# Hybrid decoder trunk: retention rotation at half 12 in a buffer of its own, decay exponentials after half 7, next norm factors by a TensorE row product

## Chip, cores and metric

One Trainium2 chip, one core. The metric is the device time of one execution in microseconds (us), the median of several runs. The trace is of one profiled execution.

## What is computed

The reference is a decoder trunk of two layers and a final norm, for one sequence of 512 tokens with 1024 channels, in float32.

```python
for l in range(DEPTH):                       # 2
    h = h + token_mixer(rms_norm(h, ln1_g[l]), w_in[l], ...)
    h = h + hier_moe(rms_norm(h, ln2_g[l]), w_group[l], ..., w1[l], w3[l], w2[l])
return rms_norm(h, final_g)

def token_mixer(u, ...):
    p = split_columns(u @ w_in)              # 4 mixers' parts and 4 x 1024 gates
    branches = (gla_mixer(...), swa_mixer(...), moba_mixer(...), retention_mixer(...))
    merged = sum(sigmoid(gate_i) * (branch_i @ w_branch[i]))
    return merged @ w_out
```

The parts that the change touches: the GLA mixer (gated linear attention) takes cumulative sums of log decays in chunks of 64 and multiplies q and k by their exponentials. The retention mixer rotates q and k, `[t1*cos - t2*sin, t1*sin + t2*cos]` over the halves of each head's 32 channels, and multiplies them by fixed decays per position. `rms_norm` multiplies each row by its scale and by a vector g of 1024 factors. `hier_moe` sends each token to 2 of 32 experts (hidden width 256).

## The kernel before, in words

**Stages.** Each layer first norms the rows (`norm_rows`, L1627, with the factors in the tile `g1`, replicated over 128 partitions), transposes them (`norm_transposes`) and computes `u @ w_in`. This is done in 24 "halves" q = 0 to 23 (list `HALVES`): a half is 24 matmuls of 128x512 (L617 to L619), since each operand is split into a high and a low part (`uH`, `uL`, `ringH`, `ringL`) and three products are summed. Halves fill PSUM banks 0 and 1 in turn. Behind a half an engine copies the bank out (ACT: `copy_out`, DVE: likewise) and so frees it for the half after next. Halves 6 and 7 hold retention q and k, copied by ACT to `rT`; 8 and 9 hold GLA q and k.

**Weights of the projection** come in units of 1 MB to a ring of four slots (SP, `fill`), ACT rounds a unit to `ringH` (`split_h`, L1194, 1.9 us), and POOL computes `ringL = raw - ringH` (`split_l`, L1494, 4.6 us). `SPLIT_AT` fixes at which q: unit 6 at q = 8, unit 8 at q = 12, unit 11 at q = 19. Halves 10 to 13 need unit 6.

**The order of the work is written out by hand.** Every engine walks through q = 0 to 23 in its own loop and does at fixed q what belongs there; engines meet only at semaphores. TensorE has the small products of the mixers in `PIECES` behind the halves: `scores(0)` (GLA) after 10, `chunk_kv(0)` after 14, `mix_out(0)` after 16, `out_transposes(0)` after 18, `scores(1)` (retention) after 19, `chunk_kv(1)` after 20, `mix_out(1)` after 21, `out_transposes(1)` after 23. `scores(br)` writes the score products of all heads to the banks A[0] to A[3] (L746) and then transposes `k2T` into A[4] (L753, signal `keys_turned`), for br = 1 after a wait for `mix_low`.

**The rotation** (DVE, `rotate`, L1751) is done at q = 16, behind `head_norm(0)`: two shuffles from `rT` into `bT` and `k2T`, four multiplications with sin and cos, two additions (L1763, L1764), and two multiplications with the decays per position into `bT` and `k2T` (L1766). It waits for its tables and for the copies of halves 6 and 7. The last two signal `rotary_done`; `scores(1)` waits for it (L742). The four tiles `qT`, `kT`, `k2T`, `bT` are shared with the GLA mixer, whose `mix_out(0)` reads `qT`. At q = 18 DVE has `out_low(0)` (L1749), the low halves of the GLA outputs, and signals `mix_low`.

**The decay sums** (DVE, `log_decay`, L1693) signal `decay_sum`. ACT at q = 6 copies half 6 out, waits for `decay_sum`, and computes four exponentials (L1327 to L1331); then it copies half 7 out, and at q = 8 splits unit 6.

**The expert stage** runs 16 pairs of experts. For each pair SP issues 6 MB of weights (`w13_half` L503, L510, `w2_half` L492), each held by the use of the slot that it goes to. TensorE multiplies rows by w1 and w3 (L1046, 32 products), transposes the next pair's rows (L1038), transposes the hidden rows (L1058) and multiplies by w2 (16 products). The last two pairs have w13 in column halves, with a wait for each. ACT: `silu`, copies; DVE: the gate product `hid`, then `out_rows`, which writes `yy`; POOL scatters `yy` to `y_dram` by indirect DMA (signal `y_stored`) and gathers rows. `g1` lies in the same room as `yy`.

**Layer boundary.** When all 14 scatters are stored, SP reads the expert rows back, four reads of 1 MB (`yb`, L580), and between the first and the second broadcasts the next norm's factors from DRAM into `g1` (L582, 512 KB). TensorE sums rows in `combine_last` (L623, L624, L629).

**The start.** TensorE first runs three products of zeros (`keep_warm(WARM, 5)`), waits for `gain_row` (1024 factors in one partition), multiplies it with a row of ones into banks 6 and 7 (L640), runs `keep_warm` again and waits for the constants. ACT copies both banks to `g1` (L1224), DVE norms the first rows. POOL's first wait is for the constants, which hold `nhalf`, the exponent -0.5 of its `pow`.

## Time and profile before

| | us |
|---|---|
| median of 3 runs (lowest, highest) | 1425.19 (1423.49, 1426.88) |
| profiled execution | 1425.45 |
| its span | 1423.5 |
| TensorE (PE) busy | 1347.3, 95% |
| DVE, ACT, POOL busy | 456.6, 451.8, 488.9 |
| mean DMA rate | 232 GB/s |

In the profile, times are microseconds from the span's start unless marked ns. A timeline row has start, length, engine, line, operation, output <- inputs, the number of merged instructions, and in brackets how long the engine had been idle and who released it. PE is TensorE, PEld its weight load, SPq the DMA issues of SyncE. An f32 matmul shows as two records.

### The profile page before, as it was taken

To read this page: it belongs to the slowest core of one execution; us is meant where nothing else is said; L and a number is where in the kernel's file an instruction comes from. 1 tells how busy PE (TensorE), PEld (TensorE's weight loads), DVE (VectorE), ACT (ScalarE), POOL (GpSimd) and SP (SyncE) were. 2 spreads that over 40 slices of the span, in tenths; PEclk is the share of its full clock that TensorE was granted. 3 is DMA by queue.
4 is the path that set the end of the run, shared out by engine and by line. 5 is a ranking of instruction groups with operands and counts; after the bars stand their busy time and mean duration, and the time that the engine had idled before them with its cause. 6 is when DMAs were issued, how large, how long until landed. Compare 5 with 4: busy or idle time off the path is not lost.

```text
span 1423.5 us, 18368 instructions
## 1 busy us (share of the span) xinstructions
PE 1347.3 (95%) x7286; PEld 924.1 (65%) x7286; DVE 456.6 (32%) x987; ACT 451.8 (32%) x836; POOL 488.9 (34%) x239
## 2 busy tenths in 40 slices
PE   8998999999999999888899989999999999988986
PEld 7787777888887533333387877778888874333333
DVE  3316564201333422111334167541103243111124
ACT  5422476322232211111244225772223321111111
POOL 3624532565750111111044343336575401111101
PEclk9999999999999999999999999999999999999999
DMA  7512222234378999999953132213243889999997
GB/s 267 190 60 89 75 75 75 75 111 140 105 257 322 393 416 419 418 420 416 400 197 103 61 106 94 68 50 106 80 164 116 277 333 409 419 420 419 420 413 287
DMA packets 134352, 329.68 MB, mean 232 GB/s; under 512 B 16630, under 2 KB 96646, under 8 KB 111738
## 3 DMA queue, kind: packets, MB, share of 16 engines
q1 hardware_dynamic: 125626, 312.80, 58.6%
q0 software_dynamic: 8640, 15.69, 2.9%
q8 instruction: 59, 0.97, 0.3%
q14 instruction: 27, 0.22, 0.0%
HBM read 310.68 MB, written 33.55 MB: 242 GB/s over the span
## 4 chain that ended last, share of the span: by engine, by line
PE 72%; DMA 10%; DVE 6%; SPq 5%; ACT 4%; issue 2%; POOL 1%; DVEq 0%; POOLq 0%; ACTq 0%
PE ps L617 16%; PE ps L618 15%; PE ps L619 15%; PE ps L1046 13%; DMA w<-in_w 10%; SPq L510 4%; PE ps L842 1%; PE ps L849 1%; PE ps L828 1%; DVE bT L1693 1%; PE ps L1038 1%; SPq L503 1%; DVE kT L1764 1%; SPq L492 1%; POOL ringL L1494 1%
## 5 line engine op out<-in xcount | busy, mean ns | idle before, releaser
L617 PE MATMUL ps<-uH,ringH 128*128 128x512 f32 x688 | 270.8, 394 | 0.0
L618 PE MATMUL ps<-uL,ringH 128*128 128x512 f32 x688 | 268.9, 391 | 0.0
L619 PE MATMUL ps<-uH,ringL 128*128 128x512 f32 x688 | 268.8, 391 | 0.0
L1046 PE MATMUL ps<-w,xT 128*64 128x512 f32 x1024 | 227.9, 596 | 14.0 <-DMA w<-in_w 13.2
L1046 PEld LDWEIGHTS ps<-w,xT 128*64 128x64 f32 x1024 | 77.2, 138 | 159.4 <-issue 152.8
L1494 POOL TENSOR_TENSOR ringL<-raw,ringH 128x2048 fp32r<-128x2048 f32 x28 | 129.6, 4633 | 118.6 <-ACT ringH L1194 118.6
L1046 PE MATMUL ps<-w,hT 128*64 128x512 f32 x512 | 123.4, 626 | 28.4 <-DMA w<-in_w 16.5
L1542 POOL TENSOR_TENSOR ringL<-raw,ringH 128x2048 fp32r<-128x2048 f32 x32 | 147.3, 4603 | 4.6 <-ACT ringH L1350 4.6
L617 PEld LDWEIGHTS ps<-uH,ringH 128*128 128x128 f32 x688 | 130.0, 189 | 28.4 <-issue 1.0
L619 PEld LDWEIGHTS ps<-uH,ringL 128*128 128x128 f32 x688 | 129.9, 189 | 27.2
L618 PEld LDWEIGHTS ps<-uL,ringH 128*128 128x128 f32 x688 | 130.0, 189 | 26.6
L1573 POOL DMA_INDIRECT y_dram<-yy,toks x28 | 28.2, 1009 | 309.7 <-DVE yy L2069 299.1
L1434 ACT ACTIVATE silu<-ps,slot_w 128x256 f32<-128x256 f32 x32 | 15.2, 474 | 332.6 <-PE ps L1046 316.5
L1545 POOL TENSOR_TENSOR merged<-merged,term 128x512 f32<-128x512 f32 x48 | 65.3, 1360 | 128.9 <-DVE term L1871 128.9
L1871 DVE TENSOR_TENSOR term<-sig,ps 128x512 f32<-128x512 f32 x48 | 33.0, 689 | 233.7 <-PE ps L619 173.3
L1354 ACT ACTIVATE sig<-ps 128x512 f32<-128x512 f32 x64 | 38.3, 599 | 219.5 <-PE ps L619 219.3
L1046 PEld LDWEIGHTS ps<-w,hT 128*64 128x64 f32 x512 | 36.9, 143 | 92.5 <-issue 72.3
L1540 POOL TENSOR_TENSOR bL<-braw,bH 128x512 fp32r<-128x512 f32 x32 | 42.2, 1318 | 118.2 <-ACT bH L1347 118.2
L2069 DVE SCALAR_TENSOR_TENSOR yy<-xg,first_choice,ps 128x512 f32<-128x512 f32 x56 | 39.4, 745 | 132.4 <-PE ps L1046 132.4
L2023 DVE SCALAR_TENSOR_TENSOR hid<-silu,slot_w,ps 128x256 f32<-128x256 f32 x32 | 15.4, 481 | 193.4 <-ACT silu L1434 193.4
L617 PE MATMUL ps<-ringH,uH 128*128 128x512 f32 (+1 forms) x192 | 70.4, 367 | 3.3 <-POOL ringL L1494 1.6
L618 PE MATMUL ps<-ringL,uH 128*128 128x512 f32 (+1 forms) x192 | 68.4, 356 | 0.0
(300 smaller groups left out, 1991.4 us busy)
## 6 DMA issues: line engine op xcount, KB each, us to landing
w<-in_w SPq DMA_DIRECT2D x176, 1024.0 KB, 18.3
raw<-in_w_in SPq DMA_DIRECT2D x52, 1024.0 KB, 5.3
w<-in_w SPq DMA_DIRECT2D x32, 512.0 KB, 18.4
raw<-in_w_out SPq DMA_DIRECT2D x8, 1024.0 KB, 5.5
yb<-y_dram SPq DMA_DIRECT2D x8, 1024.0 KB, 16.2
braw<-in_w_branch SPq DMA_DIRECT2D x24, 256.0 KB, 4.5
h_dram<-hs SPq DMA_DIRECT2D x2, 2048.0 KB, 9.1
y_dram<-attT SPq DMA_DIRECT2D x8, 512.0 KB, 10.7
```

Source lines behind the costliest of these rows:

```text
L510: sp.dma_start(w13[s][x][:, m, c * 1024:(c + 1) * 1024], src).then_inc(w13_half_in[p - NP + HALVED][c].h, 16)
L617: mm(o, h, rh, start=first, stop=False)
L618: mm(o, h, rl_, start=False, stop=False)
L619: return mm(o, l, rh, start=False, stop=last)
L1046: ins = mm(o[r], lhs[:, r], rhs[x], start=first, stop=last, skip_group_check=True)
L1354: fn(sig[:, j % 2, :], bank(b), ACT.Sigmoid).then_inc(bank_freed[b].h, 1)
L1494: gp_.tensor_tensor(ringL[:, s, :], raw[:, s, :], ringH[:, s, :].bitcast(f32), ALU.subtract).then_inc(unit_low.h, 1)
L1540: gp_.tensor_tensor(bL[x][:], braw[x][:], bH[x][:].bitcast(f32), ALU.subtract).then_inc(branch_low.h, 1)
L1542: gp_.tensor_tensor(ringL[:, s, :], raw[:, s, :], ringH[:, s, :].bitcast(f32), ALU.subtract).then_inc(unit_low.h, 1)
L1545: gp_.tensor_tensor(merged[:, :, j, :], merged[:, :, j, :], by_tile(term[:, j % 2, :]), ALU.add).then_inc(term_added.h, 1)
L1871: v.tensor_tensor(term[:, j % 2, :], sig[:, j % 2, :], bank(A[5]), ALU.mult).then_inc(term_ready.h, 1)
L2069: last = v.scalar_tensor_tensor(yy[:, cc], xg[p % 3][:, cc], first_choice[:, p:p + 1], bank(A[c]), ALU.mult, ALU.add)
```

## The change

Six edits. (1) `rotate` moves from q = 16 to q = 12 on DVE, waits also for `keys_turned` of the GLA mixer, and works in place in `rT` with the new tile `rS`, in room that the MoBA keys take later; only its last two products go to `bT` and `k2T`, and `scores(1)` reads `rT`. (2) ACT does the four decay exponentials at q = 7, behind the copy of half 7. (3) The norm factors for the next layer (and for the final norm) come as a row of 4 KB into `gain_row`, issued by SP in the weight stream of pair 6; TensorE multiplies it with ones in the last pair, ahead of w13, into banks A[2] and A[3]; ACT copies them to `g1` ahead of the last pair's silu, after all scatters are stored. The broadcast from DRAM is gone. The row of ones is set again by DVE in pair 2. (4) At the start six products of zeros stand in place of three. (5) The first copy of the factors is shared by ACT and DVE. (6) `nhalf` is set by DVE and is no longer in the constants, and POOL's first wait is for it.

```diff
+    rS = sb("rS", [P, 2, S], f32, R_T2 + 4 * KB)
-    cst = small("cst", [P, 544])
+    cst = small("cst", [P, 520]); nhalf = small("nhalf", [P, 16])
-    cdec, nhalf = cst[:, 512:513], cst[:, 520:536]
+    cdec = cst[:, 512:513]
-    g1_in = signal("g1_in", 16); gain_spread = signal("gain_spread", 0)
+    g1_in = signal("g1_in", 16, 16); gain_ready = signal("gain_ready", 2, 2)
...
@@ SyncE, the stream of expert weights @@
             for p in range(2, NP):
+                if p == 6:
+                    hold(sp, list_weights_filled.h, list_weights_filled.at(lay, 1))
+                    sp.dma_start(gain_row, a["c_next_gain"][ds(lay, 1), :]).then_inc(g1_in.h, 16)
...
             for t in range(NT):
                 sp.dma_start(yb[t][:], y_dram[2 * P * t:2 * P * (t + 1), :].rearrange("(p c) n -> p c n", c=2)).then_inc(y_back[t].h, 16)
-                if t == 0:
-                    sp.dma_start(g1[:], a["c_next_gain"][ds(lay, 1), :].partition_broadcast(P)).then_inc(g1_in.h, 16)
...
@@ TensorE @@
+        def spread_gain(b):
+
+            for c in range(2):
+                last = mm(bank(b + c), one_row, gain_row[:, c * 512:(c + 1) * 512], start=True, stop=True)
+            last.then_inc(gain_ready.h, 1)
+
         pe.wait_ge(s_init.h, 3)
-        keep_warm(WARM, 5)
+        keep_warm(2 * WARM, 5)
         pe.wait_ge(g1_in.h, 16)
-        for c in range(2):
-            last = mm(bank(6 + c), one_row, gain_row[:, c * 512:(c + 1) * 512], start=True, stop=True)
-        last.then_inc(gain_spread.h, 1)
+        spread_gain(6)
         keep_warm(WARM, 5)
...
                     pe.wait_ge(rotary_done.h, rotary_done.at(lay, 1))
+                qs, ks = (rT[:, 0, :], rT[:, 1, :]) if br else (qT, kT)
...
-                        last = mm(ps[:, A[h] * 512 + t * P:A[h] * 512 + (t + 1) * P], kT[r, tmc(t)], qT[r, tmc(t)],
+                        last = mm(ps[:, A[h] * 512 + t * P:A[h] * 512 + (t + 1) * P], ks[r, tmc(t)], qs[r, tmc(t)],
...
                     pe.wait_ge(x_copied_d.h, x_copied_d.at(lay, p + 1))
+                if p == LAST:
+                    pe.wait_ge(hidden_ready.h, hidden_ready.at(lay, 3))
+                    pe.wait_ge(g1_in.h, g1_in.at(lay, 16))
+                    spread_gain(A[2])
...
+            hold(pe, gain_ready.h, gain_ready.at(lay, 2))
             before, own = window_range(pe, lay)
...
@@ ScalarE @@
-                act.wait_ge(gain_spread.h, 1)
-                fn(g1[:], ps[:, 6 * 512:8 * 512], ACT.Copy).then_inc(gain_spread.h, 1)
+                act.wait_ge(gain_ready.h, 1)
+                fn(g1[:, 0:512], bank(6), ACT.Copy).then_inc(gain_ready.h, 1)
...
-                if q == 6:
+                if q == 7:
                     act.wait_ge(decay_sum.h, decay_sum.at(lay, 1))
                     fn(qT[:], bT[:], ACT.Exp, scale=1.0 / 16).then_inc(decay_exps.h, 1)
...
+            def next_gain():
+
+                act.wait_ge(gain_ready.h, gain_ready.at(lay, 1))
+                act.wait_ge(y_stored.h, y_stored.at(lay, 16 * NS))
+                fn(g1[:], ps[:, A[2] * 512:A[2] * 512 + 1024], ACT.Copy).then_inc(gain_ready.h, 1)
+
             def pair(p):
+                if p == LAST:
+                    next_gain()
                 act.wait_ge(up_filled.h, up_filled.at(lay, p + 1))
...
@@ GpSimd @@
-        hold(pool, cst_in.h, 32)
+        hold(pool, s_init.h, 1)
...
@@ VectorE @@
         v = nc.vector
+        v.memset(nhalf[:], -0.5)
...
             if lay == t == 0:
-                dve.wait_ge(gain_spread.h, 2)
+                dve.wait_ge(gain_ready.h, 2)
             elif t == 0:
-                dve.wait_ge(g1_in.h, g1_in.at(lay, 16))
+                dve.wait_ge(gain_ready.h, gain_ready.at(lay - 1, 2))
...
         mean_square(0, 0)
+        dve.wait_ge(gain_ready.h, 1)
+        v.tensor_copy(g1[:, 512:1024], bank(7)).then_inc(s_init.h, 1)
+        dve.wait_ge(s_init.h, 4)
         first_rows(0, 0)
...
                     dve.wait_ge(bank_freed[q % 2].h, bank_freed[q % 2].at(lay, q // 2 + 1))
+                dve.wait_ge(keys_turned.h, keys_turned.at(lay, 1))
                 other_half = [(i + DK // 2) % DK for i in range(DK)]
-                v.stream_shuffle(bT[:], rT[:, 0, :], other_half)
-                link(v.stream_shuffle(k2T[:], rT[:, 1, :], other_half))
-                v.tensor_tensor(bT[:], bT[:], sin, ALU.mult)
-                v.tensor_tensor(k2T[:], k2T[:], sin, ALU.mult)
-                v.tensor_tensor(qT[:], rT[:, 0, :], cos, ALU.mult)
-                link(v.tensor_tensor(kT[:], rT[:, 1, :], cos, ALU.mult))
-                v.tensor_tensor(qT[:], qT[:], bT[:], ALU.add)
-                link(v.tensor_tensor(kT[:], kT[:], k2T[:], ALU.add))
-                for dst, src, d in ((bT, qT, qdec), (k2T, kT, kdec)):
+                rq, rk_, oq, ok = rT[:, 0, :], rT[:, 1, :], rS[:, 0, :], rS[:, 1, :]
+                v.stream_shuffle(oq, rq, other_half)
+                link(v.stream_shuffle(ok, rk_, other_half))
+                v.tensor_tensor(oq, oq, sin, ALU.mult)
+                v.tensor_tensor(ok, ok, sin, ALU.mult)
+                v.tensor_tensor(rq, rq, cos, ALU.mult)
+                link(v.tensor_tensor(rk_, rk_, cos, ALU.mult))
+                v.tensor_tensor(rq, rq, oq, ALU.add)
+                link(v.tensor_tensor(rk_, rk_, ok, ALU.add))
+                for dst, src, d in ((bT, rq, qdec), (k2T, rk_, kdec)):
...
-                if q == 16:
+                if q == 12:
                     rotate()
...
             def pair(p):
                 dve.wait_ge(silu_ready.h, silu_ready.at(lay, p + 1))
+                if p == 2:
+                    v.memset(one_row, 1.0)
...
```

Left out are the waits that later passes over further tokens need, a count of one semaphore and the host's table.

## Rows read from the trace of the kernel before

**Rows 1.** The page: its first line, the span

```profile
span 1423.5 us, 18368 instructions
```

**Rows 2.** Waits of TensorE: us, times, longest

```profile
PE ps L1046 <- DMA w<-in_w: 29.7, 15, 4.8
...
PE ps L746 <- DVE k2T L1766: 9.7, 2, 4.9
...
PE ps L617 <- POOL ringL L1494: 1.6, 2, 0.8
```

**Rows 3.** Window: busy PE, PEld, DVE, ACT, POOL (count); clock; DMA; GB/s

```profile
480.00:690.00 210.00, 189.39 (x896) 75.67 (x894) 41.13 (x78) 29.42 (x91) 28.37 (x28) 0.98 1.02 418
```

**Rows 4.** Timeline of TensorE, layer 0: start, us, engine, line, [idle before it]

```profile
130.90 2.09 PE L746 MATMUL ps<-qT,kT 32*128 32x128 f32 x32 [4.87 <-DVE k2T L1766]
```

**Rows 5.** Windows around the stop, both layers, columns as before

```profile
131.00:136.00 5.00, 5.00 (x42) 4.29 (x43) 4.90 (x8) 0.60 (x1) 0.00 (x0) 0.50 0.00 0
136.00:141.00 5.00, 5.00 (x24) 3.85 (x26) 0.00 (x0) 0.00 (x0) 0.00 (x0) 0.89 0.02 3
...
834.00:839.00 5.00, 4.33 (x40) 3.81 (x41) 4.92 (x9) 0.60 (x1) 0.00 (x0) 0.50 0.06 19
839.00:844.00 5.00, 5.00 (x21) 4.07 (x20) 0.75 (x2) 0.00 (x0) 0.00 (x0) 0.87 0.01 3
```

**Rows 6.** Timeline of DVE, layer 0: the rotation and what stands behind it

```profile
120.61 1.44 DVE L1759 TENSOR_TENSOR bT<-bT,tabs 128x512 f32<-128x512 f32 x1
...
124.49 5.02 DVE L1764 TENSOR_TENSOR kT<-kT,k2T 128x512 f32<-128x512 f32 x1
...
130.76 1.28 DVE L1749 TENSOR_TENSOR oL<-ps,oH 128x512 fp32r<-128x512 f32 x2
```

**Rows 7.** Timeline of POOL, layer 0

```profile
80.10 4.59 POOL L1494 TENSOR_TENSOR ringL<-raw,ringH 128x2048 fp32r<-128x2048 f32 x1 [11.07 <-ACT ringH L1194]
...
124.01 4.95 POOL L1494 TENSOR_TENSOR ringL<-raw,ringH 128x2048 fp32r<-128x2048 f32 x1 [2.52 <-ACT ringH L1194]
```

**Rows 8.** Timeline of DVE, layer 0: GLA scores masked, GLA states

```profile
71.51 2.60 DVE L1708 COPY_PREDICATED attT<-cst,ps 128x512 f32<-128x512 uint32 x4 [6.46 <-PE ps L746]
...
94.69 2.18 DVE L1722 SCALAR_TENSOR_TENSOR prev<-prev,dec,ps 128x64 f32<-128x64 f32 x7 [20.52 <-PE ps L766]
```

**Rows 9.** Timeline of ACT, layer 0: the high halves of the GLA outputs

```profile
120.94 1.09 ACT L1264 ACTIVATE oH<-ps 128x512 fp32r<-128x512 f32 x2
```

**Rows 10.** Timelines, layer 0: ACT copies retention k, TensorE begins half 10

```profile
57.31 0.58 ACT L1201 ACTIVATE rT<-ps 128x512 f32<-128x512 f32 x1
...
64.52 0.50 PE L617 MATMUL ps<-ringH,uH 128*128 128x512 f32 x1 [0.79 <-POOL ringL L1494]
```

**Rows 11.** Timelines of TensorE and ACT at the start

```profile
1.25 1.65 PE L634 MATMUL ps<-lgT 128*128 128x128 f32 x6 [1.25 <-DVE windows L1623]
4.52 3.77 PE L640 MATMUL ps<-slot_of,rows_of 1*128 1x512 f32 x4 [1.62 <-DMA slot_of<-in_ln_g]
...
10.82 1.94 PE L654 MATMUL ps<-cst,ut 128*128 128x128 f32 x8 [0.95 <-DVE ut L1627]
...
20.29 1.04 PE L654 MATMUL ps<-cst,ut 128*128 128x128 f32 x8
...
8.33 1.02 ACT L1224 ACTIVATE g<-ps 128x1024 f32<-128x1024 f32 x1 [2.86 <-PE ps L640]
```

**Rows 12.** Timeline of TensorE: last pairs, row sums at L629

```profile
688.47 3.65 PE L1046 MATMUL ps<-w,xT 128*64 128x512 f32 x16 [1.36 <-DMA w<-in_w]
...
711.86 1.88 PE L629 MATMUL ps<-yb,cst 128*128 128x512 f32 x4
...
1388.62 3.65 PE L1046 MATMUL ps<-w,xT 128*64 128x512 f32 x16 [1.77 <-DMA w<-in_w]
```

**Rows 13.** DMA issues: median us from issue to landing

```profile
w<-in_w SPq DMA_DIRECT2D x176, 1024.0 KB, 18.3
...
y_dram<-yy,toks POOLq DMA_INDIRECT x28, 8.0
```

More of the change, by code:

```diff
@@ L1519, in head_scale @@
                 hold(pool, mix_means.h, mix_means.at(lay, br + 1))
-                gp_.tensor_tensor(hrs[:].rearrange("p h t -> p (h t)"), hms[:], nhalf, ALU.pow).then_inc(mix_scales.h, 1)
+                gp_.tensor_tensor(hrs[:].rearrange("p h t -> p (h t)"), hms[:], nhalf[:], ALU.pow).then_inc(mix_scales.h, 1)
             for q in range(NH):
@@ L1675, in _ @@
                 v.tensor_scalar(nsink[:], sink[:], -1.0, None, ALU.mult).then_inc(s_init.h, 1)
-                dve.wait_ge(s_init.h, 4)
+                dve.wait_ge(s_init.h, 5)
             def bank_full(q):
@@ L1755, in rotate @@
                     dve.wait_ge(bank_freed[q % 2].h, bank_freed[q % 2].at(lay, q // 2 + 1))
+                dve.wait_ge(keys_turned.h, keys_turned.at(lay, 1))
                 other_half = [(i + DK // 2) % DK for i in range(DK)]
-                v.stream_shuffle(bT[:], rT[:, 0, :], other_half)
-                link(v.stream_shuffle(k2T[:], rT[:, 1, :], other_half))
-                v.tensor_tensor(bT[:], bT[:], sin, ALU.mult)
-                v.tensor_tensor(k2T[:], k2T[:], sin, ALU.mult)
-                v.tensor_tensor(qT[:], rT[:, 0, :], cos, ALU.mult)
-                link(v.tensor_tensor(kT[:], rT[:, 1, :], cos, ALU.mult))
-                v.tensor_tensor(qT[:], qT[:], bT[:], ALU.add)
-                link(v.tensor_tensor(kT[:], kT[:], k2T[:], ALU.add))
-                for dst, src, d in ((bT, qT, qdec), (k2T, kT, kdec)):
-                    last = v.tensor_tensor(dst[:].rearrange("p (t i) -> p t i", t=NT), src[:].rearrange("p (t i) -> p t i", t=NT),
+                rq, rk_, oq, ok = rT[:, 0, :], rT[:, 1, :], rS[:, 0, :], rS[:, 1, :]
[8 more added lines that the diff above has]
+                for dst, src, d in ((bT, rq, qdec), (k2T, rk_, kdec)):
+                    last = v.tensor_tensor(dst[:].rearrange("p (t i) -> p t i", t=NT), src.rearrange("p (t i) -> p t i", t=NT),
                                            d.rearrange("p (o i) -> p o i", o=1).broadcast_to([P, NT, P]), ALU.mult)
@@ L2110, in window_lists @@
                 hold(dve, y_back[0].h, y_back[0].at(lay, 16))
+                hold(dve, gain_ready.h, gain_ready.at(lay, 1))
                 chain(v.tensor_scalar(code_kept, code_kept, -float(CAP), None, ALU.add))
@@ L2200, in tables @@
     cdec = np.exp(P * log_gamma)[head][:, None]
-    small = np.zeros((P, 544), f)
+    small = np.zeros((P, 520), f)
     small[:, 0:128], small[:, 128:384], small[:, 384:512] = ident, wmask, gmask
     small[:, 512:513] = cdec
-    small[:, 520:536] = -0.5
     half = DK // 2
```

## Prediction

> **What bounds the kernel now.** I read the page first: the profiled execution spans 1423.5 us [rows 1], took 1425.45 us with what lies around the span, and stands 0.26 us above the median of 1425.19. Then the table of waits of TensorE, since it is busy 95% of the span: the question is which of its few idle stretches the change touches. It waited 29.7 us in 15 places for expert weights, 9.7 us in two places at L746 for DVE's k2T, and 1.6 us in two at L617 for POOL's ringL [rows 2]. The first belongs to the expert stage, where the loads run at full rate: DMA share 1.02 and 418 GB/s from 480 to 690 [rows 3]. There an edit on an engine is worth something only if the stream of weights starts earlier or ends earlier. That stream is released by TensorE's own progress (L492, L510 and the holds ahead of them), so whatever TensorE gains before 450 us moves the stream too.
>
> The second wait is the rotation. TensorE reaches the retention scores after half 19 and stands 4.87 us before L746, on its way through half 20 and everything behind it [rows 4]. After the stop the array ran at its lower level, 1.2 GHz: the granted clock was 0.50 from 131 to 136 and still 0.89 over 136 to 141; in layer 1 it was 0.50 from 834 to 839 and 0.87 to 844 [rows 5]. Just before each of these stretches it had stood still.
>
> Why is the rotation late? DVE does it behind the norm of the GLA heads (q = 16), and two of its steps take the place of the work itself: 5.02 us for a 128x512 addition at L1764, and 1.44 for a multiplication at L1759, where two 128x512 subtractions at L1749 took 1.28 together [rows 6]. POOL was busy with ringL from 124.01 to 128.96 [rows 7]; the DVE addition, which reads two SBUF operands, ended 0.5 us after that. So DVE was held by POOL.
>
> **The change, part by part.** (1) *Rotation at q = 12.* It needs the retention q and k (copied out by 57.9 us [rows 10]) and, because bT and k2T are rewritten, the transposes of the GLA keys. The last DVE work before it, the masking of GLA scores, ran from 71.51 to 74.1, and DVE was then idle 20.52 us, up to L1722 at 94.69 [rows 8]. Two shuffles and eight 128x512 operations took 11.65 us (119.17 to 130.8); without the excess of L1764 (5.02 - 0.64) and L1759 (1.44 - 0.64) they are 6.5 us. They start at 74.1 and end at 80.6. POOL's next ringL starts at 80.10 [rows 7]: if DVE's last multiplication is held behind it, it ends near 84.7 + 0.7, still 9 us before DVE's next work. What is late next at L746? The GLA outputs' low halves (out_low, L1749), for the transposes behind the scores. They stood behind the rotation at 130.76 [rows 6]; now DVE takes them when ACT's copies (from 120.94, 1.09 us [rows 9]) end at 122.0, so they are done by 123.3, three microseconds before half 19 ends at 126.0 (4.87 us before 130.90). The readers of the banks that scores(1) overwrites are done before out_transposes(0), which stands ahead of half 19. So the wait goes whole: 2 x 4.87, the 9.7 us of [rows 2].
> The clock comes back with it, as nothing stops TensorE there. What it costs now, from the granted clock: layer 0, (1 - 0.50) x 5.0 + (1 - 0.89) x 5 = 3.05; layer 1, 4.33 us of busy time x 0.50 + 0.13 x 5 = 2.8 [rows 5]. Together 5.9 us. Rotation: -15.6. Bounds: at the small end -9.7, if the clock falls there all the same; -16.5 if both dips cost 3.4 each, half of the 6.8 us that a dip at 0.50 lasts at the most by these rows.
>
> (2) *Decay sums, ACT.* Today ACT stands at q = 6 for the scan, and copies retention k out only after it: 0.58 us from 57.31, between the four exponentials and the ringH of unit 6, from which POOL makes its ringL. TensorE waits 0.79 us for POOL there [rows 10]; the two layers together make the 1.6 us of [rows 2]. With the copy taken when half 7 ends, at 52.8, while ACT would be idle, ringH, ringL and TensorE come 0.5 us earlier; then TensorE is limited by the same chain with 0.3 us left. Two layers: -1.0. Bounds 0 and -1.6. DVE's bank copies and half 9 did not wait and do not.
>
> (3) *Start.* The first norm factors go out by two products of one row (L640, 3.77 us), a copy of both banks by ACT (1.02 us), and DVE's norm stands behind it [rows 11]. Halved over ACT and DVE, the copy takes 0.6 on ACT (a 128x512 copy took 0.58 us [rows 10]) and 0.7 on DVE, plus a short self-wait: -0.3. The warming products (three in 1.65 us from 1.25 [rows 11]) become six and end at 4.6, where the row products began at 4.52: +0.1. POOL's root no longer waits for the constants, but it was not the last thing that the norm waited for. Sum -0.2, bounds +0.1 and (a warm start, below) -1.8.
>
> (4) *Later norm factors.* Removed: a 512 KB broadcast from DRAM in each layer, between the first and the second 1 MB read of the expert rows. At 418 GB/s it holds the DMA engines 1.25 us. But TensorE did not wait for any of these reads at L629, and at the end POOL's sum of rows runs beside the token products; I take 0, bounds 0 and -0.4. Added: a 4 KB row (one issue on SP within a stream that has its queue full: 0), a memset on DVE in pair 2, between silu and the gate product, 0.17 us at most before TensorE's transposes of the hidden rows, in a stage whose end the loads set: 0, bound +0.3 for both layers. Two one-row products on TensorE in the last pair: at full clock a 128x512 f32 product takes 0.94 us (four records in 1.88 [rows 12]), so 1.9. Layer 1: TensorE waited 1.77 us for the first half of w13 just there (1388.62), and 1.36 more before the second: 0.0. Layer 0: its wait before the second half was 1.36 and before the first 0.27 [rows 12], so 1.9 - 1.63 = +0.3. ACT's copy of 1.02 us waits for this and for the scatters of the expert rows; ACT's next work, silu, stands behind both halves (688.47 + 3.65, so at 692.2), seven microseconds after the products: 0.
>
> Sum: -15.6 - 1.0 - 0.2 + 0.3 = -16.5. From 1425.45 this gives 1408.95, and against the median, 0.26 lower, **1408.7**.
>
> **A rule weighed against a row.** The eight transposes at 10.82 took 1.94 us; at 20.29 the like took 1.04 [rows 11]. So TensorE ran the start at its lower level, 1.2 GHz, and was at the higher one, 2.4 GHz, only after the work that began at 10.82. Earlier it had been busy from 1.25 to 2.90 and stopped up to 4.52. The added warming products close just this gap. By my sum that does nothing. The Trainium skill (TensorE: Matmul & The Clock Gate, "What's actually happening") has it that the throttled state is the default and that activity releases it; by that the row products could already run at full rate. That is the first rival.
>
> **The rivals.** *A. The start is warm.* L640 then takes 1.9 instead of 3.77 us. The factors are ready at 6.5, the norm ends at 8.5; but the constants and the first half unit, and what ACT and DVE make of it, follow no sooner, so I let half 0 start 1.6 us earlier than in my sum, not 1.9. Time 1408.7 - 1.6 = 1407.1. For: the work ahead of L640 would be without a gap. Against: the array was still slow at 10.82, after the row products and more warming.
> *B. Another wait takes the rotation's place.* If out_low or the swq copies are held by POOL's ringL (124.01 to 128.96 [rows 7]), TensorE stops 2.5 us in place of 4.87, and the clock falls all the same for half the time: half of 15.6 stays. Time 1408.7 + 7.8 = 1416.5. For: POOL runs then. Against: these DVE steps read PSUM, and such steps (L1708, four in 2.60 [rows 8]) kept their 0.65.
> *C. The weights hide it.* If the stream from 450 us on did not start earlier, both layers would end with it as before, whatever is gained ahead of it: 1425.2 less nothing, 1425. Against: its holds are TensorE's own products.
> *D. Slower.* ACT's factor copy stands before silu of the last pair and waits for the last scatter. It is issued at 673.0 in layer 0, and scatters landed after 8.0 us in the median [rows 13]; silu comes at 692.2. If its landing took more than 692.2 - 673.0 - 1.0 = 18.2 us, ACT would hold up the last pair, and from 18.2 + 8.2 = 26.4 us on, 8.2 being what a layer gains, the kernel is slower. At 32 us: 13.8 for each layer, 1408.7 + 27.6 = 1436. Against: even the weights, in the same full queues, landed in 18.3 [rows 13].
>
> **How the numbers follow.** About 0.2% (2.85 us) is what a measurement of this kernel can tell from no change. Forecast 0.50, A 0.36, B 0.07, C 0.04, D 0.03. Forecast and A together hold most; with their terms' bounds (clock loss 4 to 6.8 us in all, the decay term from 0 to 1.6, the boundary from -0.4 to +0.6) and with the spread of 3.4 us of the runs shown they reach from 1404.0 to 1412.5. B, C and D, 0.14 together, stay outside. Faster 0.93, same 0.04, slower 0.03.
>
> **What would show it.** TensorE's wait before the retention scores (L746 before) gone in both layers and the granted clock 1.00 from 120 to 141; DVE's rotation at 74 to 81 without a 5 us addition; TensorE's wait before half 10 at 0.3 instead of 0.79; the second half of w13 in layer 0 starting 0.1 to 0.4 us after its data. It is wrong if a wait of over 1 us stands at the transposes behind scores(1), if the time between half 19 and half 22 still holds a stretch at 0.50, if the row products at the start (L640 before) take 1.9 us (then A), or if the expert stage starts 8 us earlier but ends at the old time (C).

## Result and profile after

After the change the kernel takes 1413.09 us (median of 4 runs, 1411.23 to 1413.93) against 1424.34 us measured beside it: ratio 0.9917, interval 0.9899 to 0.9936. It is faster, by 11.3 us. The prediction was 1408.7, and its range, which ended at 1412.5, does not hold the median. The profiled execution took 1411.23, the lowest of the four. The page and the waits of TensorE (line waited for: total us, times, longest):

```profile
span 1409.4 us, 18412 instructions
...
PE 1347.3 (96%) x7300; PEld 923.0 (65%) x7300; DVE 453.7 (32%) x991; ACT 453.4 (32%) x838; POOL 489.1 (35%) x239
```

```profile
PE ps L1053 <- DMA w<-in_w: 24.2, 10, 4.4
...
PE ps L625 <- issue: 6.5, 2, 4.4
...
PE ps L619 <- POOL ringL L1514: 0.7, 2, 0.4
```

TensorE is busy for as long as before, 1347.3 us; what went is idle time. Against [rows 2] the wait for DVE's k2T is gone from the table, the wait for ringL has gone from 1.6 to 0.7, and the one for weights from 29.7 to 24.2. New near the top is a line that the prediction never looked at: 6.5 us in front of the row sums at L625, with "issue" as releaser, that is, with nothing in the profile to wait for.

**The rotation.** Timeline of TensorE, DVE and ACT in layer 0, answering to [rows 4, 6, 8, 10]:

```profile
123.71 1.17 PE L753 MATMUL ps<-rT 32*128 32x128 f32 x32
```

```profile
71.86 0.75 DVE L1783 STREAM_SHUFFLE rS<-rT 128x512 f32<-128x512 f32 x1
...
76.45 0.68 DVE L1790 TENSOR_TENSOR rT<-rT,rS 128x512 f32<-128x512 f32 x1
...
77.78 0.69 DVE L1792 TENSOR_TENSOR k2T<-rT,tabs 128x512 f32<-128x512 f32 x1
...
119.33 1.29 DVE L1773 TENSOR_TENSOR oL<-ps,oH 128x512 fp32r<-128x512 f32 x2 [2.31 <-ACT oH L1276]
```

```profile
51.11 0.60 ACT L1213 ACTIVATE rT<-ps 128x512 f32<-128x512 f32 x1 [4.62 <-PE ps L621]
```

```profile
62.32 0.50 PE L619 MATMUL ps<-ringH,uH 128*128 128x512 f32 x1 [0.36 <-POOL ringL L1514]
```

DVE rotates from 71.86 to 78.5, 6.6 us without the slow addition; the low halves of the GLA outputs follow ACT at 119.33; and the 32 score products take 1.17 us with no idle time in front, where they took 2.09 behind a stop. The windows over the same work, with the columns of [rows 5]:

```profile
131.00:136.00 5.00, 5.00 (x52) 4.14 (x51) 0.84 (x3) 2.39 (x2) 2.43 (x1) 1.00 0.00 0
136.00:141.00 5.00, 5.00 (x105) 4.26 (x104) 1.09 (x3) 0.81 (x4) 2.15 (x1) 1.00 0.53 158
...
834.00:839.00 5.00, 5.00 (x29) 4.12 (x26) 1.57 (x5) 3.01 (x5) 2.66 (x1) 1.00 0.36 126
839.00:844.00 5.00, 5.00 (x23) 4.13 (x23) 4.69 (x5) 0.60 (x1) 4.81 (x2) 1.00 0.15 52
```

The granted clock is 1.00 in all of them.

**Start and last pair.** Timeline of TensorE and ACT, answering to [rows 11, 12]:

```profile
4.67 1.98 PE L641 MATMUL ps<-slot_of,rows_of 1*128 1x512 f32 x4 [0.46 <-DMA slot_of<-in_ln_g]
...
8.85 1.94 PE L660 MATMUL ps<-cst,ut 128*128 128x128 f32 x8 [1.33 <-DVE ut L1648]
...
673.26 1.98 PE L641 MATMUL ps<-slot_of,rows_of 1*128 1x512 f32 x4
675.17 7.38 PE L1053 MATMUL ps<-w,xT 128*64 128x512 f32 x32
...
684.62 3.65 PE L1053 MATMUL ps<-w,hT 128*64 128x512 f32 x16 [0.47 <-ACT hT L1437]
```

```profile
675.27 1.02 ACT L1448 ACTIVATE g<-ps 128x1024 f32<-128x1024 f32 x1 [0.88 <-PE ps L641]
...
682.60 0.47 ACT L1454 ACTIVATE silu<-ps,slot_w 128x256 f32<-128x256 f32 x1 [6.30 <-PE ps L1053]
```

The first row products took 1.98 us, not 3.77: the array was at full clock. The later factors cost what was asked of them, 1.98 us on TensorE with w13 right behind, and ACT had copied them 6.3 us before silu.

**The end.** Here the time went back. Timeline of TensorE, and windows (busy PE, PEld, DVE, ACT, POOL; clock; DMA share; GB/s):

```profile
690.37 0.47 PE L625 MATMUL ps<-yH,tok_of 128*128 128x512 f32 x1 [2.10 <-issue]
...
1379.58 3.65 PE L1053 MATMUL ps<-w,hT 128*64 128x512 f32 x16 [0.47 <-ACT hT L1437]
...
1387.59 0.76 PE L625 MATMUL ps<-yH,tok_of 128*128 128x512 f32 x1 [4.36 <-issue]
```

```profile
1380.00:1383.00 3.00, 3.00 (x16) 0.86 (x12) 1.71 (x2) 0.60 (x1) 0.00 (x0) 1.00 1.00 415
1383.00:1385.00 2.00, 0.23 (x2) 0.00 (x0) 0.81 (x2) 0.60 (x1) 1.07 (x1) 1.00 1.07 438
1385.00:1387.50 2.50, 0.00 (x0) 0.00 (x0) 0.00 (x0) 0.00 (x0) 1.26 (x1) 0.82 0.62 256
1387.50:1390.00 2.50, 2.41 (x6) 1.96 (x7) 0.00 (x0) 0.00 (x0) 0.00 (x0) 0.50 0.05 16
...
1390.00:1395.00 5.00, 5.00 (x17) 3.91 (x16) 3.13 (x6) 2.30 (x4) 0.57 (x1) 0.66 0.00 0
```

In the kernel before, the same stops were these, and the window behind the first of them:

```profile
700.90 0.59 PE L624 MATMUL ps<-yL,tok_of 128*128 128x512 f32 x1 [2.62 <-issue]
...
1406.84 0.50 PE L624 MATMUL ps<-yL,tok_of 128*128 128x512 f32 x1 [0.92 <-issue]
```

```profile
700.00:705.00 5.00, 4.09 (x10) 2.70 (x10) 0.49 (x1) 0.00 (x0) 2.17 (x1) 0.66 1.02 420
```

The last w2 products begin at 1399.36 before and at 1379.58 after, 19.8 us earlier; the spans end at 1423.5 and 1409.4, 14.1 apart. The missing 5.7 us lie in the tail, the stretch behind the start of those last w2 products: the stop has grown from 0.92 to 4.36 us (3.4), and behind it the granted clock is low while TensorE works, which costs up to 0.50 x 2.5 + 0.34 x 5 = 2.9. Layer 0 has it the other way: its stop is 2.10 instead of 2.62, and the low clock behind it before (0.34 x 5 = 1.7) is gone.

By stretch, before to after: up to the expert stage of layer 0, 476.35 to 466.34, a gain of 10.0 (start 1.8, wait for half 10 0.4, rotation 7.8); the stage itself 0.4 longer; from its last w2 products to those of layer 1, 705.16 to 694.96, a gain of 10.2 (boundary 2.0, rotation 7.6, half 10 and the rest 0.6); tail, 5.7 lost. 10.0 - 0.4 + 10.2 - 5.7 = 14.1. The medians are 11.3 apart: the profiled execution of the changed kernel was the fastest of its four.

### The profile page after: what moved, and what is told of

The parts are those of the page before. It is cut to its first block, busy times and chain, and to the rows that moved or that the text cites. A ratio compares the mean times of both kernels' runs of the same rounds, so it can differ in the third digit from the quotient of the medians.

```text
span 1409.4 us, 18412 instructions
## 1 busy us (share of the span) xinstructions
PE 1347.3 (96%) x7300; PEld 923.0 (65%) x7300; DVE 453.7 (32%) x991; ACT 453.4 (32%) x838; POOL 489.1 (35%) x239
## 4 chain that ended last, share of the span: by engine, by line
PE 76%; DMA 10%; DVE 4%; SPq 4%; ACT 3%; issue 1%; POOL 1%; DVEq 0%; POOLq 0%; ACTq 0%
PE ps L619 17%; PE ps L621 16%; PE ps L620 16%; PE ps L1053 15%; DMA w<-in_w 10%; SPq L511 4%; PE ps L849 1%; PE ps L856 1%; PE ps L835 1%; DVE bT L1717 1%; PE ps L1045 1%; POOL ringL L1514 1%; PE ps L1065 1%; PE ps L946 1%; PE ps L625 1%
## 5 line engine op out<-in xcount | busy, mean ns | idle before, releaser
L1366 ACT ACTIVATE sig<-ps 128x512 f32<-128x512 f32 x64 | 38.3, 598 | 219.5 <-PE ps L621 219.4
L621 PE MATMUL ps<-ringH,uL 128*128 128x512 f32 (+1 forms) x192 | 68.8, 359 | 0.0
```

What stands on the lines that cost most here:

```text
L621: return mm(o, l, rh, start=False, stop=last)
L1366: fn(sig[:, j % 2, :], bank(b), ACT.Sigmoid).then_inc(bank_freed[b].h, 1)
```

## Experiments

**Where the stop may come from.** TensorE takes its last pair, then jumps over the code of further passes, which isn't needed here (some 240 instructions), to the row sums. The instructions are themselves loaded while the kernel runs (here from 26 to 1388 us), and the profile has a queue for it: its transfers, MB and share of the DMA engines' time.

```profile
q8 instruction: 60, 0.98, 0.3%
```

Each of these 60 transfers is of 16384 bytes. The edits lengthened TensorE's program from 15421 to 15453 instructions. In the compiled program each takes 64 bytes, so that a transfer is a piece of 256. I count places in such pieces from the start of the compiled program: 58.79 is an instruction of piece 58, 0.79 of the way through it. In layer 1 the jump stood at 58.79 with its target at 59.75; now 58.91 and 59.87. My theory: the nearer the landing is to the end of its piece, the sooner TensorE needs the next one, whose transfer was asked for late and shares the DMA engines with the expert loads. Rival: the stop belongs to the change itself, to its row products, its copies or its new wait. Four kernels:

*rotation_only*: the kernel before with the rotation alone (the tile `rS`, `rotate` at q = 12, `scores(1)` from `rT`). Its TensorE program has the length and the places of the kernel before.

```diff
+    rS = sb("rS", [P, 2, S], f32, R_T2 + 4 * KB)
...
-                if q == 16:
+                if q == 12:
                     rotate()
```

> The kernel before with the rotation alone moved (q = 12, room of its own). Theory of the parts: 9.7 us of waits and 5.9 us of low clock go, 1424.3 - 15.6 = 1408.7, and TensorE's program keeps its length, so that the expert sums at the end (from the last w2 product to the last instruction, 24.1 us before) stay as they are. Rival (another wait takes the rotation's place): the time is 1413 or more, with a wait of over 1 us or a stretch at 0.50 between halves 19 and 22. Second rival (the weights hide it): 1422 or more.

Measured: 1411.65 us against 1425.09 (0.9909, 0.9892 to 0.9926), 13.4 less. The stop before the scores is gone and the expert stage of layer 0 starts 7.7 us earlier, as forecast for a layer; the total is 2.2 short of the 15.6 expected. The stretch from the last w2 products to the end kept its 24.2 us. But the stop in front of the row sums of layer 0 was larger than before at the same place in the code:

```profile
694.45 0.39 PE L625 MATMUL ps<-yL,tok_of 128*128 128x512 f32 x1 [3.81 <-issue]
```

*decay_only*: the exponentials at q = 7 alone.

```diff
-                if q == 6:
+                if q == 7:
                     act.wait_ge(decay_sum.h, decay_sum.at(lay, 1))
```

> The kernel before with the four exponentials alone moved behind the copy of half 7. Theory: half 10 begins with a wait of about 0.3 us instead of 0.79 in both layers, 1424.3 - 1.0 = 1423.3, too small to be told by the time alone, so it is read from the traces. Rival: it does nothing, because unit 6 or something else is late too; the wait stays over 0.6.

Measured: 1425.45 (1.0003, 0.9994 to 1.0013): nothing in the time. In the timeline of TensorE the wait went down as in the full change, and a stop took it back:

```profile
64.11 0.50 PE L617 MATMUL ps<-ringH,uH 128*128 128x512 f32 x1 [0.35 <-POOL ringL L1494]
...
701.95 0.59 PE L624 MATMUL ps<-yL,tok_of 128*128 128x512 f32 x1 [4.15 <-issue]
```

In these two and in the kernel before the places are the same, and so are the instructions that stop: the second row sum behind the w2 products in layer 0 (2.62, 3.81, 4.15 us), the twelfth in layer 1 (0.92, 1.04, 1.15). The place sets where; how long the stop is hangs on something else as well.

*after_pad133*: the changed kernel, with nothing altered but 133 waits of TensorE that are long fulfilled (each is one instruction that waits for a semaphore value reached at the start). They move the jump of layer 1 to 59.43 and its target to 60.39.

```diff
             def pair(p):
                 s, n = w13_slot(p)
+                if lay == 0 and p in (8, 9, 10, 11, 12, 13, 14):
+                    for _ in range(19):
+                        hold(pe, s_init.h, 1)
```

> The changed kernel with 133 fulfilled waits added to TensorE's program, 19 in each of the pairs 8 to 14 of layer 0, where TensorE waits for weights anyway. They do no work, but put everything behind them 133 instructions further on. Theory of the place in the program: the jump over the code for later passes lands 224 instructions into a piece of 256 (32 ahead of the next) in the changed kernel, and 104 into one here, so the next piece is there in time; the stop of 4.36 us before the row sums of layer 1 and the low clock behind it go, 1413.1 - 6 = 1407. Rival (the stop comes from the new wait for the factors, from ACT's copy, or from DMA traffic in the last pair): it stays, the time is 1413 or, with the added instructions, a little more.

Measured: **1402.52** (0.985, 0.9834 to 0.9865), 10.6 us below the change without them, where 6 were expected: the estimate had counted layer 1 alone. No stop at "issue" is left in either layer; from the start of the last w2 products to the end it takes 22.9 us in place of 29.8, and from layer 0's last w2 products to layer 1's 3.3 us less. The waits of TensorE begin:

```profile
PE ps L1053 <- DMA w<-in_w: 24.6, 11, 4.7
PE ps L1053 <- ACT hT L1440: 11.8, 25, 0.5
PE ps L660 <- DVE ut L1651: 2.1, 2, 1.3
```

*before_pad32*: the kernel before with 32 such waits (8 in each of the pairs 8 to 11 of layer 0). It has none of the change, but its layer 1 places, 58.91 and 59.87.

```diff
+                if lay == 0 and p in (8, 9, 10, 11):
+                    for _ in range(8):
+                        hold(pe, s_init.h, 1)
```

> The kernel before with 32 fulfilled waits added to TensorE's program (8 in each of the pairs 8 to 11 of layer 0), which gives the jump of layer 1 the same place as in the changed kernel, with nothing of the change in it. Theory of the place: a stop of 3 to 4.5 us appears before the row sums of layer 1 (0.92 us in the kernel before), with low clock behind it, and the time is 1424.3 + 4 to 6 = about 1429. Rival (the stop belongs to the change's own waits and copies): 1424, and no stop of over 1 us there.

Measured: 1427.83 (1.0017, 1.0007 to 1.0027), 2.7 slower than the kernel before, less than the 4 to 6 expected, with the changed kernel's stop in it:

```profile
1406.70 0.77 PE L623 MATMUL ps<-yH,tok_of 128*128 128x512 f32 x1 [4.26 <-issue]
```

So the stop doesn't belong to what the edits do: 32 idle waits bring it as well.

**What the transfers show.** The trace has the start and the length of each transfer of instructions. Behind the last w2 products of layer 1 (us from the span's start; *after_pad18* and *after_pad38* come further down):

| kernel | last w2 product ends | transfer of 16 KB | TensorE goes on |
|---|---|---|---|
| before | 1403.02 | 1404.41 to 1405.49 | 1406.84 |
| after | 1383.23 | 1384.67 to 1385.75 | 1387.59 |
| *before_pad32* | 1402.43 | 1403.79 to 1404.88 | 1406.70 |
| *after_pad18* | 1386.17 | 1385.65 to 1386.72 | 1388.55 |
| *after_pad38* | 1386.52 | 1385.61 to 1386.68 | 1388.49 |
| *after_pad133* | 1379.87 | 1381.64 to 1382.71 | no stop |

In all 14 stops of the seven kernels that have them, in both layers, TensorE goes on a nearly constant time after such a transfer has landed: 1.27 to 1.52 us in the three kernels with the place of the kernel before, 1.81 to 1.87 us in the other four. So the stop is a wait for instructions. The transfer itself took 1.06 to 1.11 us each time, and in the changed kernel all 60 took 0.88 to 1.57; the length of the stop follows from when it starts. That alone isn't the cause either: in *after_pad133* it starts 1.8 us behind the last w2 product, later than the 1.4 of the changed kernel, and TensorE works on, with some 150 instructions left behind the target in place of 32.

**The parts at an equal place.** To size the edits without it, four more kernels have jump and target of layer 1 at 59.43 and 60.39: *before_pad165* and *rotation_pad165* (165 waits over the same seven pairs), *pad_one_warm* (the full change with `keep_warm(WARM, 5)` at the start again, 145 waits) and *pad_broadcast* (the full change with edit 3 undone, 153 waits). The waits of the first, the start of the third and the core of the fourth:

```diff
+                if lay == 0:
+                    for _ in range({14: 24, 13: 24, 12: 24, 11: 24, 10: 23, 9: 23, 8: 23}.get(p, 0)):
+                        hold(pe, s_init.h, 1)
```

```diff
-        keep_warm(2 * WARM, 5)
+        keep_warm(WARM, 5)
```

```diff
+                if t == 0:
+                    sp.dma_start(g1[:], a["c_next_gain"][ds(lay, 1), :].partition_broadcast(P)).then_inc(g1_in.h, 16)
...
-                if p == LAST:
-                    pe.wait_ge(hidden_ready.h, hidden_ready.at(lay, 3))
-                    pe.wait_ge(g1_in.h, g1_in.at(lay, 16))
-                    spread_gain(A[2])
...
-                if p == LAST:
-                    next_gain()
```

> The kernel before with 165 fulfilled waits of TensorE in pairs 8 to 14 of layer 0's expert stage, which put its later jump over the code of the passes that aren't needed at 59.43 pieces of 256 instructions and its target at 60.39, as in the padded changed kernel (59.43 and 60.39). My theory, that the stops in front of the row sums hang on that place alone: the two issue stops in front of the row sums (2.62 and 0.92 us before) are gone, together with some or all of the low clock behind them, and the time is 1419 to 1421.5 us, 4 to 5 below the kernel before's 1425.1. Then the padded changed kernel's 1402.5 stands some 17 to 18.5 below its equal, which is the size of the sum of the prediction with a warm start. Rival, that the waits themselves gain something elsewhere (they space the pairs): 1414 us or less, with a last w2 product that ends earlier than the kernel before's. Rival, that they cost: 1425 or more, with the pairs 8 to 14 longer.

Measured: 1419.01 (0.9954, 0.994 to 0.9968), 6.1 below the kernel before. Its stop before the scores is there as before (9.8 us in two), none stands before the row sums. Equal place against equal place, **the whole change is worth 1402.5 - 1419.0 = -16.5 us**. That this is the prediction's sum to the tenth is luck: each of the two medians is known to about 2 us, the two profiled executions (the slowest of its five and the fastest) are 18.7 apart, and the 165 waits made the expert stage of layer 0 1.0 us longer than in the kernel before (218.84 against 217.85), which the 133 did not.

> The rotation part alone, with the same 165 waits in the same pairs (jump and target at 59.43 and 60.39 pieces). My theory of the parts at an equal place: 15.6 us below the kernel before with 165 waits, so 1403.5 to 1406, no issue stop in front of the row sums, layer 1's mix_out at least 14 us earlier than in the kernel before. Rival, that something else than the place gave the padded changed kernel its 10.6 us: this kernel stays above 1409, near the unpadded rotation's 1411.7.

Measured: 1404.64 (0.9856, 0.9841 to 0.9872), 14.4 below *before_pad165*, and 15.5 between the two profiled executions (1404.11 and 1419.59). The rotation's term holds at 14.4 to 15.5. The windows of *before_pad165* over the rotation show why it can be the smaller one: there the low clock ends by 136.

```profile
131.00:136.00 5.00, 5.00 (x42) 4.34 (x43) 4.92 (x8) 0.60 (x1) 0.00 (x0) 0.53 0.00 0
136.00:141.00 5.00, 5.00 (x53) 3.89 (x52) 0.05 (x2) 0.63 (x2) 0.00 (x0) 1.00 0.01 3
```

> The whole change with the start's warming products as in the kernel before (three instead of six) and 145 waits, at the same place. Theory, that the doubled warming bought TensorE's full clock for the row products: they take 3.77 us again instead of 1.98, and the time is 1.6 to 2.0 us above the padded changed kernel's 1402.5, so 1404.1 to 1404.5. Rival, that the start's gain is taken back by the low clock that follows (7.8 us, 6.8 long, in the padded changed kernel): within 0.5 us of 1402.5, with scores of layer 0 ready at the same time.

Measured: 1403.58 (1403.43 to 1406.05; 0.9852, 0.9839 to 0.9866), 1.1 above *after_pad133*, less than the 1.6 to 2.0 expected and within the scatter of both; in the two traces the expert stage of layer 0 starts 1.6 us later (467.84 against 466.26). The row products were slow again:

```profile
4.58 3.78 PE L641 MATMUL ps<-slot_of,rows_of 1*128 1x512 f32 x4 [1.65 <-DMA slot_of<-in_ln_g]
```

> The whole change without its part on the later norm factors: the broadcast from DRAM between the layers is kept, no one-row products in the last pair, no copy by ScalarE; 153 waits, at the same place. Theory (the prediction's term of +0.3 us for layer 0 and 0 for layer 1): within 0.5 us of the padded changed kernel's 1402.5, 0.3 below it if anything. Rival, that the broadcast of 512 KB costs something at the boundary of the layers: 1 us or more above 1402.5, with mix_in of layer 1 later behind the last w2 product of layer 0. Rival, that the row products and the copy cost more than the term: over 1 us below.

Measured: 1403.37 (0.9848, 0.9834 to 0.9861), 0.9 above *after_pad133*, outside my half microsecond, though the intervals of the two overlap. The trace does not put this at the boundary: from the last w2 products of layer 0 to the transposes of the first normed rows it takes 698.21 - 686.50 = 11.71 us with the broadcast and 696.22 - 684.51 = 11.71 without, and the expert stage of layer 0 lasts 218.28 and 218.25. It lies at the start, which this kernel has in common with the full change, but which ran cold in it, at the low clock (half 0 begins at 13.60 against 11.56):

```profile
5.01 3.78 PE L641 MATMUL ps<-slot_of,rows_of 1*128 1x512 f32 x4 [0.80 <-DMA slot_of<-in_ln_g]
```

So the six warming products don't always bring the gain. In the profiled executions of kernels that have them the row products took 1.98 to 2.01 us after an idle time of 0.30, 0.31, 0.46 and 0.48 us in front, and 3.78 after 0.80, 0.81 and 1.23: it goes with when the row of factors lands. Seven traces show no more than that. The changed kernel's profiled run was a warm one, and the lowest of its four; that the other three, 1413.0 to 1413.9, were cold fits their 1.8 us and more, but they have no trace.

**The place, in steps; and the decay sums.** The changed kernel with 18, 38 and 197 waits in place of the 133 (the same loop, counts of 2 or 3, 5 or 6, and 28 or 29 in each of the seven pairs), and *pad_late_decay*, which is *after_pad133* with the exponentials at q = 6 again:

```diff
-                if q == 7:
+                if q == 6:
                     act.wait_ge(decay_sum.h, decay_sum.at(lay, 1))
```

> The whole change with 18 fulfilled waits (spread over pairs 8 to 14 of layer 0). Jump of layer 1 at 58.98 pieces of 256 instructions, its target at 59.94: 15 instructions are left of the piece where TensorE lands. My theory of the stop: behind the jump the engine soon runs out of the piece that it has, and waits for the next one, whose load began late and competes with the weights. With so few instructions left the stop is there, of 3 to 5 us in layer 1 at or near the first row sums, and in layer 0 (jump 29.00, target 29.96) too; the time is 1411 to 1416 us, as the unpadded change's 1413.1 or above. Rival, that any padding takes the stop away: about 1402.5.

Measured: 1411.28 (0.9898, 0.9882 to 0.9914). Stop of 2.38 us, smaller than my 3 to 5:

```profile
1388.55 0.47 PE L625 MATMUL ps<-yH,tok_of 128*128 128x512 f32 x1 [2.38 <-issue]
```

> The whole change with 38 waits. Jump of layer 1 at 59.06, target at 60.02: TensorE has just entered piece 59 when it jumps (15 instructions in), and lands at the start of piece 60. Theory: piece 60 has been asked for only since the entry into 59, so it is late at the jump, and the stop stands at the jump itself, 1 to 5 us before the first row sum; time 1408 to 1415. Rival, that only the instructions left behind the target count (here 250): no stop, time about 1402.5. The two differ in what a jump across a boundary costs.

Measured: 1408.55 (0.9876, 0.9859 to 0.9893). It stops although it lands with 250 instructions left, so a landing just behind a piece's start is no cure; whether it stopped at the jump or behind it the trace cannot show, since both lie before the first row sum:

```profile
1388.49 0.47 PE L625 MATMUL ps<-yH,tok_of 128*128 128x512 f32 x1 [1.97 <-issue]
```

> The whole change with 197 waits. Jump of layer 1 at 59.68, target at 60.64: 92 instructions are left of the piece. Theory: most of the lead is there, a stop of 0 to 1 us among the later row sums, time 1402 to 1405. If the stop is as large as in the unpadded change (4.4 us), the theory of the lead falls.

Measured: 1405.02 (0.9854, 0.9839 to 0.9868), no stop before the row sums. It is slower than with 133 because 28 waits in a pair no longer hide: five pairs of layer 0 stand 0.78 to 0.96 us, 4.4 in all.

```profile
574.00 0.65 PE L1053 MATMUL ps<-w,xT 128*64 128x512 f32 x2 [0.78 <-issue]
```

| target in layer 1 | stop before the row sums, layer 1 | layer 0: target, stop | kernels |
|---|---|---|---|
| 59.75 | 0.92, 1.04, 1.15 (at the twelfth) | 29.80: 2.62, 3.81, 4.15 (at the second) | before, *rotation_only*, *decay_only* |
| 59.87 | 4.36, 4.26 (at the first) | 29.89: 2.10; 29.93: 2.58 (at the first) | after, *before_pad32* |
| 59.94 | 2.38 (at the first) | 29.96: 2.32 (at the first) | *after_pad18* |
| 60.02 | 1.97 (at the first) | 30.04: 1.82 (at the first) | *after_pad38* |
| 60.39 | none | 30.41 or 30.45: none | *after_pad133* and five others |
| 60.64 | none | 30.66: none | *after_pad197* |

The longest stop of layer 1 stands at 59.87 and not nearer to the end of the piece, and the same kernel that stops 4.36 us there stops 2.10 at 29.89. So the theory that the stop grows towards the end of the piece is not borne out; which places stop and which don't is shown; why the transfer starts sooner or later, and with it the order of the lengths, is not explained. Nor does a trace show where in the compiled program the transferred pieces begin: it may be some instructions away from my count.

> The padded change (133 waits, jump and target at 59.43 and 60.39) with the decay exponentials' order as in the kernel before: the three of the retention halves' decay behind the wait of quarter 7 instead of ahead of it. Theory (the prediction's 0.5 us a layer): the waits of TensorE for the key of half 10 are 0.8 us each again instead of 0.4, and the time is 0.8 to 1.0 above the padded change's 1402.5, so 1403 to 1404, which the scatter of the runs (1400.9 to 1404.8) hardly lets one tell. Rival, that it is hidden: waits 0.8, and the scores of layer 0 ready as early as before.

Measured: 1404.84 (1403.86 to 1406.16; 0.9857, 0.9839 to 0.9874), 2.3 above *after_pad133* where 0.8 to 1.0 was expected. The wait in front of half 10 is back, and the GLA scores come at 68.57 instead of 67.86, 0.7 later, of which half 0 was 0.4 late already (11.95 against 11.56):

```profile
62.90 0.50 PE L619 MATMUL ps<-ringH,uH 128*128 128x512 f32 x1 [0.80 <-POOL ringL L1517]
```

A further 1.1 us arose in the expert stage of layer 0 (219.4 against 218.3 us), which no edit touches; the runs of both scatter by 2 to 4 us. The term of about 1 us is borne out by the waits (1.6 against 0.7 in all); in layer 1 half 0 to the GLA scores takes 60.83 us here and 60.37 in *after_pad133*. The 2.3 is not explained.

## Why the prediction was right and where it was wrong

**The step that failed** is the one that the sum does not contain. It took the time that TensorE gains up to the last w2 products to be the time that the kernel gains. Term (4) priced the two row products added to the last pair, and no term asked what added code does to the instructions' own loading. Over the tail it cost 5.7 us (3.4 in the stop, up to 2.9 in the clock), while layer 0 got 2.0 back. The padded kernels say the same: without stops the kernel after is 10.6 us faster (6.5 of stops and 2.9 of clock in its trace) and the kernel before 6.1 (3.5 and 1.7), so 4.5 of net loss. Of the 16.5 forecast, 11.3 was measured: 5.2 is missing, and these 4.5 are most of it. The sign and the order of the effect could have been asked of the trace of before, since two stops with the releaser "issue" stood before its row sums and the low clock stood behind the first.

**Rotation, -15.6:** right. The traces show 7.8 and 7.6 in the two layers, and 14.4 to 15.5 came at an equal place. DVE's span of 6.5 us was 6.6; POOL's ringL, from 77.94, met only its last product (77.78, 0.69) and did not slow it; ringL itself took 4.99 us instead of 4.59.

**Decay exponentials, -1.0:** right in the waits (0.4 for each layer, 0.9 in the table). In layer 1 half 0 to the GLA scores takes 60.35 to 60.37 us in four traces with the exponentials at q = 7 and 60.79 to 60.84 in five without. Alone it cannot be seen in the time, since another stop changed by more.

**Start, -0.2:** it was -1.8 in the profiled execution, so rival A came true there, to which I gave 0.36. It is not a constant of the kernel: it came in four of seven such traces. The argument against it, that the array was still slow at 10.82 [rows 11], does not decide, as it can fall back to low clock behind a warm start; in the trace of after the norm's transposes at 8.85 took 1.94 us again. The Trainium skill (TensorE: Matmul & The Clock Gate, "What's actually happening") has activity release the throttled state, and the row products of four of the seven traces with the closed gap agree: 1.98 to 2.01 us instead of 3.77. The other three took 3.78.

**Later norm factors, +0.3:** the row products cost nothing that the paired kernels show (218.28 and 218.25 us of expert stage without and with them), and the boundary took 11.71 us both ways, so the removed 512 KB was worth nothing, as taken.

**Rivals.** B, another wait in the rotation's place, did not come: no wait stood there. The argument against it was weak, since POOL stood idle from 69.03 to 80.10 while L1708 ran [rows 7, 8]; the trace of after has what it lacked, DVE's swq copies from 123.82 of 0.69 us each beside POOL's ringL (121.77 to 126.36), as long as before without it (0.68 and 0.69). C, that the weights hide it, neither: the expert stages moved by the full gain. D, ACT's copy late, neither: it ran at 675.27, silu at 682.60.

## What to carry to other kernels

Look for idle time with no releaser in front of code behind a jump before an edit that adds instructions, and price it as an unknown in both directions. Where a long straight program runs beside full DMA queues, compare variants at an equal place in the program: some hundred harmless instructions moved this kernel by 10.6 us, more than any edit but the rotation did. Of the kernels run here *after_pad133* is the fastest, 1402.5 against 1413.1 and 1425.1; it holds only as long as the program's length does.

## What the runs showed that I had not expected

Padding made both kernels faster: 133 fulfilled waits -10.6 us, 165 of them -6.1 us. The stop's instruction repeats exactly at an equal place, and its length does not (2.62 to 4.15 us in layer 0). It falls where the DMA engines are full (share 1.00 and 1.07 from 1380 to 1385), and TensorE went on at 1387.59, after the share had dropped to 0.62; *that* the transfer of instructions starts late because of the loads is my reading of this and was not tried by itself. The trace shows only that it took no longer than elsewhere, 1.09 us, and that it started 1.4 us behind the last w2 product. Fulfilled waits cost nothing that shows up to 22 in a pair; at 23 to 24 they show 0.4 and 0.7 us in all, and at 28 4.4 us in five places.
